# The order of expert weight transfers in a two-layer decoder with a mixture of experts

## The edit

The next expert's up and down go in front of the gate of the expert after it. The matrices are now begun as g0 u0 d0 g1 u1 d1 g2 u2 d2, and so on to g15 u15 d15. Slots, semaphores, sizes and the work of all other engines stay.

```diff
                 load_matrix(l, 1, 0, UP, sp.snap(turn + 1))
                 load_matrix(l, 2, 0, DOWN, sp.snap(turn + 1))
                 load_matrix(l, 0, 1, ODD, sp.snap(gate_turn + 1))
+                load_matrix(l, 1, 1, UP, sp.snap(turn + 2))
+                load_matrix(l, 2, 1, DOWN, sp.snap(turn + 2))
                 with sp.Fori(0, NEXP // 2 - 1) as j:
-                    for i, first in ((1, EVEN), (2, ODD)):
-                        load_matrix(l, 0, sp.snap(2 * j + i + 1), first, sp.snap(gate_turn + j + 2))
-                        load_matrix(l, 1, sp.snap(2 * j + i), UP, sp.snap(turn + 2 * j + i + 1))
-                        load_matrix(l, 2, sp.snap(2 * j + i), DOWN, sp.snap(turn + 2 * j + i + 1))
-                load_matrix(l, 1, NEXP - 1, UP, sp.snap(turn + NEXP))
-                load_matrix(l, 2, NEXP - 1, DOWN, sp.snap(turn + NEXP))
+                    for i, first in ((0, EVEN), (1, ODD)):
+                        load_matrix(l, 0, sp.snap(2 * j + i + 2), first, sp.snap(gate_turn + j + 2))
+                        load_matrix(l, 1, sp.snap(2 * j + i + 2), UP, sp.snap(turn + 2 * j + i + 3))
+                        load_matrix(l, 2, sp.snap(2 * j + i + 2), DOWN, sp.snap(turn + 2 * j + i + 3))
```

## What the kernel has to compute

```python
def expert_block(args):
    xblk, e = args
    a = jax.nn.silu(xblk @ w_gate[e]) * (xblk @ w_up[e])
    return a @ w_down[e]
...
yb = lax.map(expert_block, (xb, blk_e)).reshape(rows, D)
out = jnp.zeros((T + 1, D), jnp.float32).at[row_tok].add(yb * row_gate[:, None])[:T]
```

## Where the time went without the edit

| | before |
|---|---|
| median of 3 runs | 1366.09 us (1365.68 to 1370.46) |
| profiled execution | 1370.7 us, span 1369.0 us |
| TensorE busy | 1122.7 us (82%) |
| weight queue, share of 16 DMA engines | 77.6%, 440.08 MB |
| chain that ended last | PE 61%, DMA 29%, issue 6% |
| of the chain: up matrices, down matrices | 23%, 6% |
| granted TensorE clock | 0.908 |

### Its profile

The page is one execution under the profiler, slowest core; times in us unless marked ns, Lnnn a source line. Parts: engine busy times, 40 slices in busy tenths (PEclk is TensorE's granted clock), DMA queues, the critical chain, the costliest instruction groups (busy, mean ns, idle before and its releaser), DMA issues.

```text
span 1369.0 us, 17057 instructions
## 1 busy us (share of the span) xinstructions
PE 1122.7 (82%) x6068; PEld 571.9 (42%) x6069; DVE 312.4 (23%) x791; ACT 182.1 (13%) x373; POOL 4.6 (0%) x12
## 2 busy tenths in 40 slices
PE   7999877799977768679799975999998876577775
PEld 5776443344433233224577644445443332222232
DVE  0443531111111111112254443001111111111113
ACT  2233210001000100001223320100000100000100
POOL 0000000000000000000000000000000000000000
PEclk9999878899988899789899986999999998778888
DMA  9814319899999999999931430656989999999994
GB/s 367 360 62 164 143 44 426 350 419 428 429 428 428 429 428 429 429 428 423 419 135 62 185 143 13 246 199 264 383 326 374 429 429 428 428 428 428 428 429 204
DMA packets 34712, 444.83 MB, mean 325 GB/s; under 512 B 4080, under 2 KB 4336, under 8 KB 5872
## 3 DMA queue, kind: packets, MB, share of 16 engines
q1 hardware_dynamic: 33520, 440.08, 77.6%
q0 software_dynamic: 1152, 4.19, 0.8%
HBM read 443.22 MB, written 1.05 MB: 325 GB/s over the span
## 4 chain that ended last, share of the span: by engine, by line
PE 61%; DMA 29%; issue 6%; DVE 3%; SPq 1%; ACT 0%; DVEq 0%; ACTq 0%
DMA ring<-in_w_up_dram 23%; PE lo L566 13%; PE lo L670 9%; PE lo L554 9%; PE acc L453 8%; DMA ring<-in_w_down_dram 6%; PE acc L431 5%; PE lo L541 3%; PE acc L529 3%; PE acc L622 1%; PE lo L836 1%; PE acc L505 1%; PE lo L493 1%; PE acc L729 1%; PE lo L529 1%
## 5 line engine op out<-in xcount | busy, mean ns | idle before, releaser
L566 PE MATMUL lo<-ring,work 128*32 128x512 f32 x2112 | 276.0, 671 | 150.7 <-DMA ring<-in_w_up_dram 131.4
L566 PEld LDWEIGHTS lo<-ring,work 128*32 128x32 f32 x2112 | 68.2, 121 | 339.0 <-issue 164.0
L554 PE MATMUL lo<-ring,work 128*64 128x512 f32 x672 | 153.0, 611 | 26.4 <-issue 23.5
L541 PEld LDWEIGHTS lo<-work,h 128*128 128x128 f32 x1088 | 130.2, 193 | 53.8 <-issue 49.7
L541 PE MATMUL lo<-work,h 128*128 128x128 f32 x1088 | 146.6, 285 | 2.5 <-DVE work L1266 2.5
L670 PE MATMUL lo<-ring,work 128*128 128x512 f32 x288 | 126.8, 601 | 15.8 <-issue 15.8
L453 PE MATMUL acc<-actT,ring 128*128 128x256 f32 x512 | 119.2, 388 | 0.0
L453 PEld LDWEIGHTS acc<-actT,ring 128*128 128x128 f32 x512 | 98.6, 195 | 14.7 <-issue 1.6
L554 PEld LDWEIGHTS lo<-ring,work 128*64 128x64 f32 x672 | 48.3, 140 | 125.9 <-issue 116.6
L670 PEld LDWEIGHTS lo<-ring,work 128*128 128x128 f32 x288 | 55.2, 193 | 84.7 <-issue 84.7
L1324 DVE TENSOR_TENSOR work<-lo,work 64x512 f32<-64x512 f32 x22 | 15.0, 682 | 291.8 <-ACT work L1008 291.8
(11 more groups left out here) (183 smaller groups left out, 691.8 us busy)
## 6 DMA issues: line engine op xcount, KB each, us to landing
ring<-in_w_gate_dram SPq DMA_DIRECT2D x64, 2048.0 KB, 12.9
ring<-in_w_up_dram SPq DMA_DIRECT2D x64, 2048.0 KB, 18.7
ring<-in_w_down_dram SPq DMA_DIRECT2D x64, 2048.0 KB, 24.1
ring<-in_w_in_dram SPq DMA_DIRECT2D x24, 1024.0 KB, 25.0
ring<-in_w_out_dram SPq DMA_DIRECT2D x8, 1024.0 KB, 29.5
ln_gb<-in_ln_dram POOLq DMA_DIRECT2D x8, 512.0 KB, 7.0
cst<-in_consts_dram SPq DMA_DIRECT2D x1, 1544.0 KB, 17.9
h<-in_x_dram SPq DMA_DIRECT2D x1, 1024.0 KB, 5.2
```

The source lines that it names most:

```text
L541: mm = nc.tensor.matmul(lo[:, 2 + k // 4, (k % 4) * P:(k % 4 + 1) * P], h[:, t, k * P:(k + 1) * P], place_t[:, t], start=(k % 4 == 0 and t ...
L554: mm = nc.tensor.matmul(lo[half * W:(half + 1) * W, bank, :], lhsT, ring[:, s, at:at + 512], start=start, stop=stop, skip_group_check=True)
L566: return nc.tensor.matmul(lo[at * T:(at + 1) * T, bank, :], lhsT, ring[:, s, col:col + 512], start=start, stop=stop, skip_group_check=True)
```

## Expected

The prediction took weight transfers to bound the expert stages and priced later refilling of the DMA queue: 1366.1 + 6.8 (layer 0) + 6.3 (layer 1) = 1379.2 us. It predicted 1379 us, 8 times in 10 between 1373 and 1385.

## On the chip

Run time went up by 0.93%.

With the new order the kernel takes 1378.95 us (median of 6 runs, 1378.56 to 1383.31) and the kernel before 1366.05 us (6 runs, 1365.68 to 1370.85). The ratio is 1.0093 with a 95% interval of 1.0071 to 1.0115: 12.9 us slower.

The account below looks back on a forecast made before the run.

Parts of the forecast that it names:

- The sum of the prediction: Both layers' expert stages: 1366.1 us before plus 6.8 us in layer 0 and 6.3 us in layer 1 gives 1379.2 us.
- In full stretches the order is free: Expert stages with DMA engines fully busy at 428 to 429 GB/s: no order of the transfers changes their speed.
- Layer 0, 6.8 us predicted: Layer 0's last idle stretch: restart moves from the gate issued at 268.15 to the up free at 274.99, costing 6.8 us.
- Layer 1, 6.3 us predicted: Layer 1's last idle stretch, ending at 1033.77: the same count of matrices is reached at 1040.1, costing 6.3 us.
- The prediction's general sentence: Drained weight queue, expert stages: transfers resume on the release of an up and not of a gate; no separate size.
- The way to a time that is not slower: Expert stages: ups and downs up to one matrix earlier save up to 9.8 us, 1356 us; faster by over 0.5% 0.05.

## Afterwards

### Why the prediction was right

**The main cause.** In each expert stage the weight queue runs dry early on for the last time and is full from there to the end; the new order puts off the moment from which it is full. In layer 0 the queue started again, before, when a gate buffer came free; with the new order that gate stands behind an up and a down, and the queue starts again only when the one up buffer comes free, 6.2 us later as counted from the third expert's start. In layer 1 the queue waits for a down's buffer in both kernels; before, one more gate had gone ahead of that wait, and with the new order this gate has still to move behind it. All the matrices that are left follow back to back, so the delay goes through to the end of the layer: 6.3 us in layer 0 and 5.8 us in layer 1 by the traces, 12.1 us together, and 12.9 us by the medians (1366.05 to 1378.95 us, ratio 1.0093, 1.0071 to 1.0115). That in layer 0 a queue's wait, and not the DMA engines' speed, is the cause is shown by moving one single gate behind the up and the down, the one that ended the hole there: its ratio was 1.0064 (1.0051 to 1.0077), and layer 0 became 7.2 us longer in the trace while layer 1 stayed within 0.2 us. For layer 1 the runs show that the cost comes with the early experts' new order (511.7 against 505.9 us from the first expert to the end, and 505.6 us with the new order at the late experts alone); the one gate is read from the traces and was not moved by itself.

**How much of the hit was luck.** The sum of the prediction, 6.8 and 6.3 us on top of 1366.1 us, gave 1379.2 us, 0.25 us from the measured median. By the traces each of its two terms is 0.5 us too large, and 0.8 us of the difference of the medians lies in neither stage; the interval of the ratio, 9.7 to 15.7 us, is too wide to place them. The mechanism is right; that the sum came out to a quarter of a microsecond is luck.

**In full stretches the order is free.** The prediction took this from a DMA share of 1.01 at 428 to 429 GB/s. With the new order from expert 9's up on, the time was that of the kernel before (ratio 1.0004, 0.9989 to 1.0019); with the new order up to there alone it was 1.0102 (1.0088 to 1.0117), as slow as the full change. The Trainium skill, DMA: Bandwidth & Descriptors, Specifications, states a fabric ceiling of 435 GB/s and a limit of about 358 GB/s for each core from HBM, as half of what a stack gives to two cores. This case's traces agree with the first, since they hold 427 to 429 GB/s for over 300 us; this kernel runs on one core, and the same traces lie above the second.

**Layer 0, 6.8 us predicted, 6.3 us in the trace.** The sum took the distance between the gate's issue at 268.15 us and the up's at 274.99 us. After the change the restart is at 270.65 us, 12.57 us after the third expert's start; before it was 6.34 us after. That is 6.2 us, mostly since the third expert's first matmuls went a little faster in the later trace (15.85 against 16.32 us for 64). The absolute times are misleading here: 270.65 against 268.15 looks like 2.5 us, because this trace reached the third expert 3.7 us earlier.

**Layer 1, 6.3 us predicted, 5.8 us in the trace.** No single pair of issues gives this one. The sum counted matrices: the down issued until 1025.4 us, 4.9 us for its second half, 9.8 us for the gate behind it, against the last restart at 1033.77 us. The step that carries it is that a queue behind a wait loses what it could have moved meanwhile, a gate in this case, and the trace has that gate being issued at 1027.94 us, 7.7 us behind the first issue of the down. Counted in the same way in the later trace, from the down's second issue at 1027.6 us and with the same 4.9 and 9.8 us, the same number of matrices has moved 190.1 us after the layer's first expert began, against 184.0 us before: 6.1 us. The prediction's general sentence, that a drained queue now resumes with an up and not with a gate, holds for layer 0 alone; here both orders wait for a down.

**The way to a time that is not slower.** Ups and downs do stand one matrix earlier, but that would help only if the last landing didn't set the end. TensorE waits for ups grew from 131.4 to 143.6 us in total. They can't be read as the cause: the kernel with the new order up to expert 9 and the old one behind had 145.0 us of such waits, 97.7 us of them in the part with the old order, where the kernel before has 69.2 us, and the one with the new order at the late experts alone 131.7 us in all. In these runs a wait on a full queue shows where the lost time comes out.

**Why a wait in the queue holds up the DMA engines.** After the change no transfer is issued between 248.4 and 270.65 us, although the buffer of the next gate is free by about 264.4 us (in the trace of before its issue came 6.3 us after the third expert's start, which is at 258.08 us here); the DMA share from 266 to 274 us is 0.33. The Trainium skill, DMA: Bandwidth & Descriptors, Anatomy of one DMA, which follows a transfer issued from GpSimd, states that the DMA engines themselves don't wait on semaphores and that the issuing sequencer does so before dispatch; the trace agrees for the transfers issued by SyncE, with the 22 us between these issues.

### What to carry to other kernels

In a queue that starts its transfers in order, put the load whose buffer comes free first in front of loads whose buffers come free later; in such a queue a deeper buffer is worth something only while nothing with a shallower one stands ahead of it. To price a change of order, look in the trace for the last moment at which the queue runs dry, and ask in the new order when the same amount of data has been moved: that delay is the cost here, whether a later restart makes it (layer 0) or a transfer that is still to come (layer 1). Reordering behind that moment was free here while the queue stayed full (ratio 1.0004). To test it, move one transfer at that place and not all of them.

### What the runs showed of the hardware

The times of the kernel before fall into groups: 1365.7 to 1366.1 us in four of the six runs, 1370.5 and 1370.9 us in the other two (the 17 runs beside the experiments spread from 1365.3 to 1374.2 us without such a gap). Differences of a few us between the traces come with TensorE's clock in layer 0. The same 64 matmuls of the first expert took 10.01 us in the trace of before and 8.41 us in the trace with the new order at the late experts alone, and the 64 of the second 16.27 and 15.45 us; the granted clock was 0.55 in the window 220 to 230 us of before, in which TensorE had been idle for 8.0 us ahead of the second expert, that is mostly at 1.2 GHz of its two levels, 1.2 and 2.4. In this kernel a slower start of these experts delays the restart of the weight queue, so it goes through to the end in the same way as the change does: 2.4 us of the 2.7 us by which the span of that trace (1366.3 us) is shorter than the one of before (1369.0 us). Another part arises in layer 0's attention: the trace of before began its first expert at 195.79 us and the one of after at 193.54 us, 2.3 us earlier, though the transfers issued until then are the same in both. The granted clock was 0.83 from 20 to 30 us and 0.94 from 30 to 60 us before, and 1.00 in both stretches after; the first 32 matmuls of L453 took 8.84 us in the one and 7.15 us in the other. From the first expert's start to the third's, the trace of before took 66.0 us and the one of after 64.5 us. So the 8.2 us between the two spans are, to 0.1 us, the 12.1 us of the expert stages less these 2.3 and 1.5 us. That the two groups of times differ by the same is not shown, since no execution of before out of the faster group was traced.
